# Order of the LayerNorm, projection and mask work, and the PSUM banks of the pointwise matmuls

### What is the reference?

```python
proj = jnp.einsum('bsd,de->bse', h, w_in[l])
q, k, v, glu, gates = jnp.split(proj, SPLIT_POINTS, axis=-1)
q = apply_rope(q.reshape(B, S, N_HEADS, 2, HEAD_DIM), cos, sin)
k = apply_rope(k.reshape(B, S, N_HEADS, 2, HEAD_DIM), cos, sin)
...
att = chunk_causal_diff_attention(q, k, v, lam)   # softmax(qk0) - lam * softmax(qk1), times v
att = rms_norm(att, subln_g[l]) * (1.0 - lam_init)
...
u = ga * jax.nn.sigmoid(gb)
u = causal_depthwise_conv(u, dw_kernel[l], dw_bias[l])
u = jax.nn.silu(layer_norm(u, conv_ln_g[l], conv_ln_b[l]))
conv = jnp.einsum('bsc,cd->bsd', u, w_pw2[l]) + b_pw2[l]
...
mixed = jnp.einsum('bsd,de->bse', g_att * att + g_conv * conv, w_out[l])
h = layer_norm(DEEPNORM_ALPHA * h + mixed, ln1_g[l], ln1_b[l])
ff = jnp.square(jax.nn.relu(jnp.einsum('bsd,df->bsf', h, w_ff1[l])))
ff = jnp.einsum('bsf,fd->bsd', ff, w_ff2[l])
h = layer_norm(DEEPNORM_ALPHA * h + ff, ln2_g[l], ln2_b[l])
```

### Which lines change?

The first head's projections stand beside eight LayerNorm units, four blocks to a unit, instead of sixteen with two blocks each; GpSimd centers one unit ahead of the rotation that it does. The first `spread` of TensorE comes before the last convolution step. The pointwise matmuls write the banks 4 to 7 instead of 0 to 3, and wait for the convolution's evictions and the last rotation instead of the copies out of the banks 0 to 3; ScalarE interleaves the first eight of its evictions with silu, ahead of its second `spread`. In attention VectorE masks a slot at the end of its work of two slots before.

```diff
--- before.py
+++ after.py
@@ -611,11 +611,12 @@
         own.mark(ins)
         own.hold()
 
-    for i in range(16):
-        center(i)
-        rope(units[2 * i])
-        rope(units[2 * i + 1])
-    for n in range(16, 32):
+    center(0)
+    for i in range(8):
+        center(i + 1)
+        for u in units[4 * i:4 * i + 4]:
+            rope(u)
+    for n in range(9, 32):
         center(n)
     prev = None
     for n, slot in enumerate(slots):
@@ -753,13 +754,15 @@
         tg, dc = o // KC, o % KC
         if o == 0:
             pe.wait_ge(s["d_wpw"], 16)
-            pe.wait_ge(s["s_bc"], 4)
+
+            pe.wait_ge(s["s_y"], 32)
+            pe.wait_ge(s["s_rope"], NB)
         if dc == 0:
             pe.wait_ge(s["s_z"], 8 * (tg + 1))
         if o >= 4:
             pe.wait_ge(s["s_cm2"], o - 3)
         for c in range(KC):
-            mm = pe.matmul(P8[:, o % 4, :], k.wpw[:, c, dc * 128:(dc + 1) * 128], k.zT[tg % 2][:, c, :],
+            mm = pe.matmul(P8[:, 4 + o % 4, :], k.wpw[:, c, dc * 128:(dc + 1) * 128], k.zT[tg % 2][:, c, :],
                            start=(c == 0), stop=(c == KC - 1))
         mm.then_inc(s["s_pw2"], 1)
 
@@ -771,9 +774,9 @@
             stats(u - 3)
     conv(14)
     stats(13)
+    spread(0)
     conv(15)
     stats(14)
-    spread(0)
     stats(15)
     pe.wait_ge(s["s_norm"], 2)
 
@@ -993,7 +996,7 @@
     def pointwise(o):
         tg, dc = o // KC, o % KC
         ac.wait_ge(s["s_pw2"], o + 1)
-        ac.activation(out=k.cm[:, dc, tg * 512:(tg + 1) * 512], in_=P8[:, o % 4, :], func=AF.Identity,
+        ac.activation(out=k.cm[:, dc, tg * 512:(tg + 1) * 512], in_=P8[:, 4 + o % 4, :], func=AF.Identity,
                       bias=k.pvh[:, 16 + dc:17 + dc], scale=0.5).then_inc(s["s_cm2"], 1)
 
     ac.wait_ge(s["d_init"], 80)
@@ -1004,11 +1007,12 @@
             root(0)
     spread(0)
     root(1)
-    for n in range(16):
+    for n in range(8):
         silu(n)
+    for n in range(8, 16):
+        silu(n)
+        pointwise(n - 8)
     spread(1)
-    for o in range(8):
-        pointwise(o)
     for n in range(16, 32):
         silu(n)
         pointwise(n - 8)
@@ -1314,17 +1318,18 @@
         own.hold()
         ve.tensor_tensor(out=k.cm[:, h, sl], in0=A[:, :], in1=C[:, :], op=ALU.add).then_inc(s["s_merge"], 1)
 
-    for i in range(16):
+    for i in range(8):
         scale(i)
-        rope(units[2 * i])
-        rope(units[2 * i + 1])
-    for n in range(16, 32):
+        for u in units[4 * i:4 * i + 4]:
+            rope(u)
+    for n in range(8, 32):
         scale(n)
     diff, norm, ready = None, [], []
+    for slot in slots[:2]:
+        if slot.b.last:
+            mask(slot.b)
     for n, slot in enumerate(slots):
         b = slot.b
-        if b.last:
-            mask(b)
         for u in slot.done("proj"):
             rope(u)
         if diff is not None:
@@ -1336,6 +1341,9 @@
         while ready and ready[0][0] <= n:
             merge(*ready.pop(0)[1])
         ready += [(n + 2, (u.h, u.i // 2)) for u in slot.done("gate") if u.i % 2]
+
+        if n + 2 < len(slots) and slots[n + 2].b.last:
+            mask(slots[n + 2].b)
     difference(diff)
     for _, b in norm:
         normed(b)
```

### What does the profiler show before the change?

One profiled execution on the slowest core, in us unless ns is written; L12 is line 12 of the kernel. 1 busy time (PEld: TensorE's weight loads), 2 busy tenths in 40 slices (PEclk: granted clock), 3 DMA queues, 4 the chain that ended last, 5 costly groups with the idle time before them and its releaser, 6 DMA issues.

```text
span 1845.6 us, 42571 instructions; the slowest of 8 cores (1823.9 to 1845.6 us)
## 1 busy us (share of the span) xinstructions
PE 1644.8 (89%) x15584; PEld 1033.8 (56%) x15584; DVE 925.6 (50%) x2465; ACT 828.2 (45%) x946; POOL 449.3 (24%) x961
## 2 busy tenths in 40 slices
PE   1898966798989999899998999979779999999997
PEld 0565654347767667666676767756434444444443
DVE  4546235326465654656546565453536175264434
ACT  1111112366766666666666766668432041131220
POOL 2123125434343333433334333321100000000000
PEclk9999988899999999999999999989989999999999
DMA  9464686111342523424234020192334655564551
GB/s 140 90 127 106 131 153 108 18 27 36 65 71 33 82 45 53 82 33 82 44 53 82 11 42 14 16 162 52 112 119 139 181 194 164 168 202 148 175 183 69
DMA packets 156298, 175.74 MB, mean 95 GB/s; under 512 B 120256, under 2 KB 133952, under 8 KB 147264
## 3 DMA queue, kind: packets, MB, share of 16 engines
q1 hardware_dynamic: 131520, 109.34, 23.0%
q0 software_dynamic: 24576, 63.68, 18.1%
HBM read 181.10 MB, written 34.60 MB: 117 GB/s over the span
## 4 chain that ended last, share of the span: by engine, by line
PE 69%; DVE 11%; issue 7%; DMA 6%; ACT 3%; POOL 2%; DVEq 0%; ACTq 0%; SPq 0%; POOLq 0%
PE P L903 12%; PE P L793 11%; PE P L934 10%; PE P L836 10%; PE P L817 7%; PE P L797 6%; PE P L762 3%; PE P L702 3%; ACT PT L1024 3%; PE P L859 2%; DMA cb<-cblk 2%; PE P L717 2%; PE P L923 1%; DVE ra L1272 1%; DMA zd<-cq 1%
## 5 line engine op out<-in xcount | busy, mean ns | idle before, releaser
L1024 ACT ACTIVATE PT<-P,cst 128x1024 bf16<-128x1024 f32 (+1 forms) x576 | 581.8, 1064 | 256.1 <-PE P L817 253.5
L836 PE MATMUL P<-VX,PT 128*128 128x129 bf16 x4352 | 316.7, 223 | 49.6 <-DVE PT L1279 47.4
L836 PEld LDWEIGHTS P<-VX,PT 128*128 128x128 bf16 x4352 | 282.5, 99 | 90.0 <-issue 61.1
L1269 DVE CAST VX<-P 128x128 bf16<-128x128 f32 x256 | 74.4, 290 | 273.7 <-PE P L793 272.7
L817 PE MATMUL P<-KQ 64*128 64x128 bf16 x4352 | 190.8, 219 | 20.5 <-ACT PT L1024 13.7
L793 PE MATMUL P<-wqkv,xo_bf 128*128 128x384 bf16 x1024 | 207.3, 340 | 0.0
L1076 ACT ACTIVATE hr<-P,cst 128x512 f32<-128x512 f32 x128 | 86.4, 684 | 208.7 <-PE P L903 208.7
L598 POOL TENSOR_TENSOR kq<-ra,rb 128x64 bf16<-128x64 f32 (+1 forms) x256 | 106.7, 417 | 297.6 <-DVE rb L1273 297.5
L793 PE MATMUL P<-wqkv,xn 128*128 128x256 bf16 x1024 | 145.0, 278 | 25.8 <-DVE rb L1273 24.1
L817 PEld LDWEIGHTS P<-KQ 64*128 64x128 bf16 x4352 | 131.6, 95 | 62.1 <-issue 28.2
L903 PE MATMUL P<-h1T,W 128*128 128x512 bf16 x608 | 135.2, 384 | 17.3 <-DMA h1T<-h1b 17.3
(11 more groups left out here) (130 smaller groups left out, 2008.5 us busy)
## 6 DMA issues: line engine op xcount, KB each, us to landing
W<-wfb SPq DMA_DIRECT2D x39, 1024.0 KB, 6.5
Wb<-wfb SPq DMA_DIRECT2D x25, 1024.0 KB, 6.3
wfb<-w_ff POOLq DMA_DIRECT2D x16, 1024.0 KB, 8.5
xo<-xown POOLq DMA_DIRECT2D x16, 512.0 KB, 4.1
y<-h POOLq DMA_DIRECT2D x16, 512.0 KB, 3.4
wqkv<-w_qkv POOLq DMA_DIRECT2D x8, 768.0 KB, 7.5
ud<-ust SPq DMA_DIRECT2D x16, 320.0 KB, 3.1
U<-ud SPq DMA_DIRECT2D x16, 320.0 KB, 3.9
```

Of the source, the lines that this page charges most:

```text
L836: mm = pe.matmul(P8[:, 4 + b.jj % 2, c * 129:(c + 1) * 129], pt[:, c, i * 128:(i + 1) * 128], k.VX[b.h % 2][:, sl, 0:129], start=(b.first ...
L1024: ac.activation(out=k.PT[b.n % NP][:, :, 0:n], in_=P8[:, 2 * b.buf:2 * b.buf + 2, 0:n], func=AF.Exp, bias=cst[:, 0:1], scale=0.125).then_i ...
```

### How fast was the old version?

| | before |
|---|---|
| time, median of 3 runs | 1858.94 us (1840.79 to 2067.56) |
| profiled execution, time | 1846.6 us |
| its span (slowest core) | 1845.6 us |
| TensorE matmul busy | 1644.8 us, 89% |
| VectorE / ScalarE / GpSimd busy | 925.6 / 828.2 / 449.3 us |
| chain that ended last | PE 69%, DVE 11%, issue 7%, DMA 6%, ACT 3%, POOL 2% |
| first head's projections | about 279 to 349 us |
| pointwise matmuls (L762) | 348.9 to 407 us |

### What was predicted before the run?

The prediction took the GpSimd-VectorE ring to bound the LayerNorm stage and TensorE's mask waits to lengthen attention: 1846.6 - 31 (stage) - 17 (masks) = about 1799 us, range 1778 to 1826.

### Faster or slower?

Faster: a run takes 3.1% less time than it did.

The kernel after takes 1788.3 us (median of 4 runs, 1783.55 to 1790.19) against 1851.47 us before, measured beside it; the ratio is 0.9689, 95% interval 0.9662 to 0.9717. The 1851.47 us is the median of four runs, of which one was slow (2067.56 us), and the ratio is of the fast runs alone. The kernel is 3.1% faster, some 57 us. The forecast was 1799 us, range 1778 to 1826.

What follows compares the result with a forecast made beforehand.

Steps and rivals of the forecast that it cites:

- The mask was forecast at 17 us: Attention: of TensorE's 47.4 us in 53 waits for the mask, masking two slots earlier was to save 17 us.
- takes part of it back: Attention: the next wait, for the difference freeing the output bank, was to offset part of the mask's gain; 17 of 47 left.
- The ring through GpSimd: LayerNorm beside first projections: GpSimd centers, VectorE scales and rotates, GpSimd combines, then centers again; 4.38 us a round, sixteen rounds.
- The stage was forecast at 31 us off: LayerNorm stage, first head's projections and pointwise matmuls: about 31 us shorter in sum, all on the path.
- First, the projections: First head's projections: eight rounds at the engines' own work, TensorE 38 us, plus second spread 2.8 us; 42 us with hand-overs.
- 70 us from about 279 us on: LayerNorm stage before the change: sixteen ring rounds of 4.38 us from 279 us, pointwise matmuls beginning at 348.9.
- Second, the pointwise matmuls: Pointwise matmuls: 57 us instead of 58, eight more centers beside them at 1.16 us each fitting under 1.7 a tile.
- the way to a slower kernel: Attention: VectorE waiting at early masks delays TensorE 0.1 us in all 576 slots; about 1850 us; chance of slower 0.02.
- the earlier first spread brought its 2 us: Start of the LayerNorm stage: the first spread moves into an idle stretch, starting the stage some 2 us earlier.

### Why was the prediction right, and where its sizes were wrong?

Times of a stretch below are medians over the eight cores of a profiled execution.

**The main cause is the earlier mask.** VectorE works in order, and at the start of each head, where every slot or every second one ends a query block, it had the rotation, the difference and the normalization (with its wait for GpSimd's root) to do before the mask that TensorE was waiting for. With the masks alone moved, the kernel took 1813.3 us against 1848.22, ratio 0.9808, and attention, from its first to its last values matmul, went from 889.6 to 858.2 us while TensorE's wait for the mask fell from 47.4 to 7.3 us; with everything else of the change but not the masks, 1826.14 us, ratio 0.9883, and attention stayed at 890.5. The product of the two ratios is 0.9693; the whole change measured 0.9689. So about 35 of some 57 us are the mask's, and about 22 the LayerNorm stage's.

**The mask was forecast at 17 us and brought about 37.** The mechanism was right and the size off. The step that failed reads that the next wait, for the difference that frees the output bank, "takes part of it back", with 17 of the 47 us left. That wait rose only from 0.2 to 4.0 us, in 8 waits. TensorE's waits for mask and bank together fell from 47.6 to 11.2 us, and attention by 37.1. Moving the mask over its neighbours one at a time, otherwise as in the kernel after, gave attention of 890.5 us in the old place, 876.3 ahead of the normalization, 866.0 ahead of the difference too, and 852.5 ahead of the rotation as well, which is the place of the kernel after, nominally two slots ahead: three parts of 14.2, 10.3 and 13.5 us. TensorE's waits for mask and bank in these four were 46.8, 32.1, 22.7 and 11.2 us, which bears the parts out; a single part is uncertain by some 5 us, as attention took 852.5 to 858.2 us in four kernels with the mask in the same, earliest place. With the mask ahead of the difference, the chain of waits still goes through the rotation (0.28 and 0.20 us) and the mask (0.37 us) to the values matmul.

**The ring through GpSimd was named rightly.** Centering one unit ahead, with sixteen units left beside the projections, and the banks and the first spread moved, brought the stretch from first projection to first pointwise matmul from 74.8 to 55.4 us, and the whole kernel to 1787.65 us in its run, within the spread of the full change (1783.55 to 1790.19). Eight units without the center ahead took 63.8 us there. The forecast gave the cut to both parts together; the center ahead is enough, and halving the units then adds nothing to the total (117.6 us to the first values matmul with sixteen units, 119.9 with eight). The forecast left out the pointwise matmuls' banks. The wait of the first pointwise matmul was 3.3 us for ScalarE's copies before and 1.5 us for the last rotation after, 1.8 us less; whether the banks gave more was not tried by itself.

**The stage was forecast at 31 us off and gave 18.7** (-21.6 and +2.9). Two terms were too good. **First, the projections:** 42 us were taken from TensorE's own 2 x 2.38 us for four blocks, plus 2.8 us for the second spread and about 1 us of hand-overs. Two blocks took 2.67 us, since a ring through PSUM bank 7 was left: 1.47 us of matmuls, the rotation 0.41 + 0.34 us, the rest hand-overs and the copy of the values; TensorE stood still 0.33 us in each. Sixteen times 2.67 us and 2.7 us of spread are 45.4 us. The Trainium skill, Perfetto Trace Analysis, section "Optimization Strategy", says that such a gap, repeated through a stretch, can mean too few buffers for the next tile; the trace agrees, two banks in turn and 0.33 us at each return to one of them, though a third bank was not tried.

The other 8 us of the measured 53.2 lie at the two ends. The first round took 8.2 us, on most cores 5.9 of it a wait for the first rotation, which stands behind VectorE's statistics of the LayerNorm; the second took 4.2 us, with matmuls at a lower clock; and 1.5 us passed before the first pointwise matmul. The forecast reckoned with 70 us from about 279 us on, where the projections in fact begin near 274 us, with such a first round of 6.7 us. That it grew by 1.5 us is mostly a price of the center ahead: two centers (2.30 us) now run beside VectorE's first two steps of splitting the mean, which take 2.20 and 1.07 us instead of 1.46 and 0.29. With eight units and the center not ahead, one center stood there and the first round took 7.1 us.

**Second, the pointwise matmuls:** the step failed that the eight more centers stand beside them at no cost, "1.16 us each, which fits under 1.7 us a tile". Beside VectorE's scale a center took 1.50 us (twelve in 17.95 us), still under 1.7 but with little slack, and the centers of the second half began late, since ScalarE had put its copy of the second spread behind eight pointwise evictions: GpSimd waited 4.70 us for it. TensorE then waited 2.70 us for the normalized units and was granted 0.83 of the clock from 350 to 360 us. The stretch took 66.7 us instead of 63.8; with sixteen units and the copy ahead of the evictions it took 62.2. Those two were changed together, so their shares are open.

**The errors went opposite ways.** The stage gave 12 us less than forecast and the masks about 20 more, so the forecast of 1799 us lay only 11 us above the measured 1788.3. That it lay so near is in part luck. VectorE standing at a mask whose exponential is still to come, the way to a slower kernel, did happen: on the slowest cores' traces its waits for the exponential in attention rose from 5.5 to 18.4 us. They cost nothing that could be seen: attention was shortest in just that arrangement. Whether the earlier first spread brought its 2 us stays open: the start of the stage differs by more than that from core to core.

### What carries over to other kernels?

Where engines work in order, look in the chain of waits for a short operation (here a mask of 0.4 us) that another engine needs at once and that stands behind long ones that nobody needs yet; moved ahead by one round of work it can give back most of its wait (here 47 us fell to 7). Look too at whether that engine has the slack to stand there early; VectorE, busy for 53% of the span, had it here. When a ring of two engines is cut, write down the next ring (here one PSUM bank: matmuls, rotation, two hand-overs) and price the stretch by that, not by the busiest engine. Before more elementwise work is put on VectorE and GpSimd side by side, price it at what it takes side by side.

### What was not expected of the hardware?

The scale on VectorE (two float32 inputs of 128x512 in SBUF) takes 0.68 us alone, and 17.76 / 12 = 1.48 us when GpSimd centers at the same time; the center takes 1.15 us alone and 1.50 us beside it. Both lines of the kernel after, 32 instructions each (ns min/median/max):

```profile
L1223 DVE TENSOR_TENSOR t<-t,brstd x32: 677/1525/1651, 277.1 to 366.5; 128x512 f32<-128x512 f32 x32
```
```profile
L538 POOL TENSOR_TENSOR t<-cm,bmean x32: 1153/1368/1610, 270.8 to 364.9; 128x512 f32<-128x512 bf16 x32
```

For the scale the kernel before had nearly the same maximum (1643 ns) but a median of 693, since its center and scale mostly took turns. The Trainium skill, SBUF — State Buffer, section "SBUF: two separate sides", says that a VectorE operation with two SBUF inputs and a GpSimd operation that reads SBUF lock a shared pair of ports against each other for the whole instruction. The trace agrees in that both get longer side by side; but a pair finishes every 1.5 us, where strict turns of 0.68 + 1.15 us would make 1.83, so here the two still overlap in part. At the start of the stage it looks more like strict turns: VectorE's cast of 128x128 (0.23 us alone) and the subtraction behind it (0.29 us alone) took 2.20 and 1.07 us, and each ended within 0.2 us after one of two centers did. The cast had begun 0.9 us before the first of these, while GpSimd issued a transfer.
